# Attention heads of a decoder layer: steps by query tiles of both heads instead of query groups of one head

**Trace summary.** The page is one execution under the profiler, slowest core; times in us unless marked ns, Lnnn a source line. Parts: engine busy times, 40 slices in busy tenths (PEclk is TensorE's granted clock), DMA queues, the critical chain, the costliest instruction groups (busy, mean ns, idle before and its releaser), DMA issues. The chain is left out here.

```text
span 2132.2 us, 25951 instructions
## 1 busy us (share of the span) xinstructions
PE 2014.5 (94%) x9224; PEld 1643.4 (77%) x9224; DVE 1234.6 (58%) x1666; ACT 905.5 (42%) x1515; POOL 736.0 (35%) x490
## 2 busy tenths in 40 slices
PE   5899999999998999999989988697899999999998
PEld 4788888888887777778768767586688888888886
DVE  6855555555456366565565666435955655555555
ACT  5433333333335344544545545404533333333334
POOL 2656556530000241241241234401665656530000
PEclk9999999999999989989989986798999999999999
DMA  3443535458665010110110111512253543558663
GB/s 140 162 159 141 185 129 192 149 210 283 195 195 175 30 40 26 36 40 25 35 40 25 35 40 55 188 50 79 101 205 128 182 159 133 193 188 300 193 195 140
DMA packets 94304, 275.81 MB, mean 129 GB/s; under 512 B 10224, under 2 KB 14576, under 8 KB 88560
## 3 DMA queue, kind: packets, MB, share of 16 engines
q1 hardware_dynamic: 94192, 274.39, 37.7%
HBM read 189.94 MB, written 80.22 MB: 127 GB/s over the span
## 5 line engine op out<-in xcount | busy, mean ns | idle before, releaser
L703 PE MATMUL banks<-ffn_x_operands_hi 128*128 128x512 f32 x616 | 240.0, 390 | 0.0
L706 PE MATMUL banks<-ffn_x_operands_hi,ffn_x_operands_lo 128*128 128x512 f32 x616 | 239.9, 389 | 0.0
L705 PE MATMUL banks<-ffn_x_operands_lo,ffn_x_operands_hi 128*128 128x512 f32 x616 | 239.8, 389 | 0.0
L1216 DVE TENSOR_TENSOR heads_wt_lo<-banks,heads_wt_hi 128x512 fp32r<-128x512 f32 (+2 forms) x224 | 105.3, 495 | 189.8 <-ACT heads_wt_hi L1065 189.4
L965 POOL TENSOR_TENSOR w_lo<-w_raw,w_hi 128x1024 fp32r<-128x1024 f32 x22 | 52.5, 2386 | 384.6 <-ACT w_hi L1029 384.6
L1343 PE MATMUL banks<-first_hi,w_hi 128*128 128x512 f32 x384 | 164.5, 428 | 4.9 <-ACT heads_rot_in L1086 2.8
L958 POOL TENSOR_TENSOR scaled_rows<-scaled_rows,heads_stay 128x128 f32<-128x128 f32 (+3 forms) x64 | 90.0, 1412 | 220.1 <-DVE heads_stay L1175 220.1
L401 ACT ACTIVATE scaled_rows<-banks 128x512 f32<-128x512 f32 x132 | 78.6, 596 | 202.9 <-PE banks L690 202.9
L1065 ACT ACTIVATE heads_wt_hi<-banks 128x512 fp32r<-128x512 f32 (+2 forms) x224 | 93.2, 447 | 162.5 <-PE banks L1399 162.1
L516 DVE TENSOR_TENSOR scaled_rows<-banks,scaled_rows 128x512 f32<-128x512 f32 x132 | 91.1, 690 | 120.9 <-PE banks L690 74.3
L1344 PE MATMUL banks<-first_lo,w_hi 128*128 128x512 f32 x384 | 156.6, 408 | 0.0
(11 more groups left out here) (185 smaller groups left out, 5106.4 us busy)
## 6 DMA issues: line engine op xcount, KB each, us to landing
w_raw<-in_ffn_w_gate SPq DMA_DIRECT2D x22, 1024.0 KB, 6.9
ffn_up_raw<-in_ffn_w_up SPq DMA_DIRECT2D x22, 1024.0 KB, 6.0
ffn_down_raw<-in_ffn_w_down SPq DMA_DIRECT2D x22, 1024.0 KB, 5.0
down_operands<-ffn_down_raw SPq DMA_DIRECT2D x22, 1024.0 KB, 7.2
w_raw<-h_operands SPq DMA_DIRECT2D x52, 256.0 KB, 2.8
ffn_up_raw<-h_operands SPq DMA_DIRECT2D x52, 256.0 KB, 3.0
ffn_down_raw<-h_operands SPq DMA_DIRECT2D x50, 256.0 KB, 3.0
w_raw<-in_w_in SPq DMA_DIRECT2D x24, 512.0 KB, 4.2
```

Of the source, the lines that this page charges most:

```text
L703: pe.matmul(out, hi[:, 0, tok], hi[:, 1, :], start=(opens and c == 0), stop=False, skip_group_check=True)
L705: pe.matmul(out, hi[:, 0, tok], lo[:, 1, :], start=False, stop=False, skip_group_check=True)
L706: last = pe.matmul(out, lo[:, 0, tok], hi[:, 1, :], start=False, stop=(c == NP - 1), skip_group_check=True)
L1216: last = dve.tensor_tensor(dst, b.ps[:, bank, cols], hi.bitcast(F32), ALU.subtract)
```

**Old kernel.**

| what | before |
|---|---|
| time, median of 3 runs | 2137.63 us (2135.22 to 2137.99) |
| the profiled execution's own time | 2134.03 us |
| span of the profiled execution | 2132.2 us |
| TensorE (PE) busy in the span | 2014.5 us, 94% |
| VectorE (DVE), ScalarE (ACT), GpSimd (POOL) busy | 58%, 42%, 35% |
| granted TensorE clock, mean of the span | 0.959 |
| stretch 790 to 880 us (heads): PE, DVE, ACT busy | 86.76, 55.27, 46.71 of 90 us; clock 0.94 |
| stretch 1240 to 1330 us (last runs): PE, DVE, ACT busy | 78.92, 59.45, 48.39 of 90 us; clock 0.79 |

**Task.**

```python
def stick_breaking_attention(q, k, v):                 # 8 heads, strictly causal
    z = einsum('bhqd,bhkd->bhqk', q_blk, k) * scale
    log_beta = log_sigmoid(z)
    log_stay = where(mask, log_sigmoid(-z), 0.0)       # mask: key < query
    later = cumsum(log_stay, axis=3, reverse=True) - log_stay
    weights = where(mask, exp(log_beta + later), 0.0)
    return einsum('bhqk,bhkd->bhqd', weights, v)

def dilated_mixture_attention(q, k, v):                # 8 heads, rotary q and k
    # patterns (window, dilation) = (128,1), (512,4), (2048,16), each a softmax,
    # mixed by their denominators: one softmax of z plus the log of the count of patterns
...
def token_mixer(h, w_in, sb_out_norm, dil_out_norm, w_out):
    q_sb, k_sb, v_sb, q_dl, k_dl, v_dl = split(h @ w_in)
    o_sb, o_dl = stick_breaking_attention(...), dilated_mixture_attention(...)
    return concatenate([rmsnorm(o_sb), rmsnorm(o_dl)]) @ w_out
```

**Modification.** A step is now one query tile of 128 tokens of both heads, so that step s has s+1 key tiles for each head. The score matmuls of the two heads (64 rows each, the upper and the lower half of the array) are issued in turn into different banks. The causal mask is added by matmuls of 64 rows too (two halves for each head) instead of one of 128 rows. High and low part of the transposed weights lie side by side and go through one matmul of 256 columns with the values; three of the four quarters of its result are then added by two operations of VectorE instead of one. The scores of step s+1 stand behind the first transposed bank of step s, not ahead of it. The projection units are placed anew. A run has 20 transposed banks, as before.

```diff
-UNITS = ((1, 3), (0, 2, 2), (1, 0, 4, 3), (0, 3, 3, 0, 2), (2, 6), (0, 2, 2), (0, 3, 1, 1), (0, 2, 2, 2, 1))
+UNITS = ((2, 2), (2, 2), (2, 4, 2), (3, 2, 3), (2, 1, 3, 2), (2, 1, 3, 2), (2, 1, 3, 1, 0), (0, 0, 1, 0, 0))
...
+def turned_tiles(s, j):
+    return [(a, k) for a in range(2) for k in range(s + 1)][4 * j:4 * j + 4]
+def banks_of(s):
+    return (s + 2) // 2
...
-        wt_hi = sb("wt_hi", [P, TT, QG], F32R)
-        wt_lo = sb("wt_lo", [P, TT, QG], F32R)
+        wt = sb("wt", [P, 4, 4, 2, P], F32R)
...
             def values_out(it, kind, s):
...
-                dve.tensor_tensor(o_stage[rows, g * QG:(g + 1) * QG], b.ps[0:HEAD, BANK_PV, 0:QG], o_low[:, :],
-                                  ALU.add).then_inc(o_copied, 1)
+                dve.tensor_tensor(o_low[:, :, :], values[0:HEAD, :, 1, :], o_low[:, :, :], ALU.add
+                                  ).then_inc(o_low_sum, 1)
+                dve.wait_ge(o_low_sum, n)
+                dve.tensor_tensor(o_stage[:, :, s * P:(s + 1) * P], values[0:HEAD, :, 0, :], o_low[:, :, :], ALU.add
+                                  ).then_inc(o_copied, 1)
...
             def scores(it, kind, s):
...
-                for a in range(2):
...
-                        pe.matmul(out, q_hi[rows, qt], k_hi[rows, c0:c1], start=True, stop=False)
-                        if kind == SB_KIND and c1 == nk:
-                            pe.matmul(z[a][:, nk - P:nk], ident_r[:, :], neg_r[:, :], start=False, stop=False)
-                        pe.matmul(out, q_hi[rows, qt], k_lo[rows, c0:c1], start=False, stop=False)
-                        last = pe.matmul(out, q_lo[rows, qt], k_hi[rows, c0:c1], start=False, stop=True)
-                    last.then_inc(z_ready, 1)
+                heads = [slice(a * HEAD, (a + 1) * HEAD) for a in range(2)]
...
+                    for a, rows in enumerate(heads):
+                        pe.matmul(out[a], q_hi[rows, qt], k_hi[rows, c0:c1], start=True, stop=False)
+                    if kind == SB_KIND and c1 == nk:
+                        for half in range(2):
+                            for a, rows in enumerate(heads):
+                                pe.matmul(z_of(s, a)[:, nk - P:nk], mask_r[rows, 2 + half, :], mask_r[rows, half, :],
+                                          start=False, stop=False)
+                    for a, rows in enumerate(heads):
+                        pe.matmul(out[a], q_hi[rows, qt], k_lo[rows, c0:c1], start=False, stop=False)
+                    for a, rows in enumerate(heads):
+                        last = pe.matmul(out[a], q_lo[rows, qt], k_hi[rows, c0:c1], start=False, stop=True)
+                        if c1 == nk:
+                            last.then_inc(z_ready, 1)
...
             def weighted_values(it, kind, s, j, v_turn):
...
-                for kk in range(2):
...
-                    pe.matmul(out, v, wt_hi[:, part, cols], start=(k == 0), stop=False)
-                    last = pe.matmul(out, v, wt_lo[:, part, cols], start=False, stop=end)
+                for i, (a, k) in enumerate(turned_tiles(s, j)):
+                    last = pe.matmul(values[:, a, :, :], v_both[kind][:, k, a, :], wt[:, wt_slot(s, j), i, :, :],
+                                     start=(k == 0), stop=(k == s))
...
             def step(it, kind, s, proj=True, last=False):
...
-                if not (last and s == STEPS - 1):
-                    scores(nit, nkind, ns)
...
                     turn_weights(it, kind, s, j, proj)
+                    if j == 0 and not (last and s == STEPS - 1):
+                        scores(nit, nkind, ns)
                     values_behind(it, kind, s, j, 2)
```

More of the change, by code:

```diff
@@ L742, with ends_before, bank_count, wt_slot @@
 ROTATE_BEHIND = 1
-UNITS = ((1, 3), (0, 2, 2), (1, 0, 4, 3), (0, 3, 3, 0, 2), (2, 6), (0, 2, 2), (0, 3, 1, 1), (0, 2, 2, 2, 1))
+UNITS = ((2, 2), (2, 2), (2, 4, 2), (3, 2, 3), (2, 1, 3, 2), (2, 1, 3, 2), (2, 1, 3, 1, 0), (0, 0, 1, 0, 0))
 ENDS = {next(s for s in range(STEPS) if sum(map(sum, UNITS[:s + 1])) >= KT * (j + 1)): j for j in range(HALVES)}
-TURNS = 22
-def turn_index(s, j, v_turn):
[L752 to L765, removed]
+def ends_before(s, j):
+    return s in ENDS and units_between(s, j)[0] < KT * (ENDS[s] + 1) <= units_between(s, j)[1]
+def turned_tiles(s, j):
+    return [(a, k) for a in range(2) for k in range(s + 1)][4 * j:4 * j + 4]
+def banks_of(s):
+    return (s + 2) // 2
+def bank_count(s):
+    return sum(banks_of(u) for u in range(s))
+BANKS = bank_count(STEPS)
+TURNS = BANKS + 2
+def turn_index(s, j, v_turn):
+    return 1 + bank_count(s) + j + (v_turn and s == STEPS - 1)
+def wt_slot(s, j):
+    return (bank_count(s) + j) % 4
 def banks_back(it, kind, s, j, n):
@@ L776, in banks_back @@
             it, kind, s = (it, 0, STEPS - 1) if kind == 1 else (it - 1, 1, STEPS - 1)
-        j = s % 4
+        j = banks_of(s) - 1
     return it, kind, s, j - n
@@ L783, in values_done @@
     bank = banks_back(it, kind, s, j, 2)
-    return bank[:3] if bank and bank[3] == bank[2] % 4 else None
+    return bank[:3] if bank and bank[3] == banks_of(bank[2]) - 1 else None
 def v_turned_in(it, kind, s, project):
@@ L800, in units_between, with heads_block @@
     return start, start + UNITS[s][j]
-def heads_block(nc, b, sem, norm, w_in, neg_mask, log_count, cos, sin, o_dram, w_out, group_gain):
+def heads_block(nc, b, sem, norm, w_in, mask, log_count, cos, sin, o_dram, w_out, group_gain):
     with ExitStack() as ctx:
@@ L814, in heads_block @@
         log_count_sb = sb("log_count", [P, SEQ])
[L815 to L818 removed]
+        mask_f = sb("mask_f", [P, 4, P])
+        wt = sb("wt", [P, 4, 4, 2, P], F32R)
+        o_stage = sb("o_stage", [HEAD, 2, SEQ])
         w_raw, w_hi, w_lo = [b.w_raw[:, i, :, :] for i in range(2)], b.w_hi, b.w_lo
@@ L849, in heads_block @@
         out_w_hi_done, out_w_gained, out_w_split = (sem(f"out_w_{n}") for n in ("hi_done", "gained", "split"))
-        pv_ready, o_low_done, o_copied = sem("pv_ready"), sem("o_low_done"), sem("o_copied")
+        pv_ready, o_low_done, o_low_sum, o_copied = (
+            sem("pv_ready"), sem("o_low_done"), sem("o_low_sum"), sem("o_copied"))
         o_stored = [sem(f"o_stored{h}") for h in range(2)]
@@ L854, in heads_block, with n_keys, z_first, z_of @@
         BANK_PV, BANK_TURN, BANK_PROJ = 4, 5, 7
-        z = [b.ps[:, 2 * a:2 * a + 2, :].rearrange("p a c -> p (a c)") for a in range(2)]
+        z_banks = [b.ps[:, 2 * a:2 * a + 2, :].rearrange("p a c -> p (a c)") for a in range(2)]
+        values = b.ps[:, BANK_PV, :].rearrange("p (a n c) -> p a n c", a=2, n=2)
+        def n_keys(s):
+            return P * (s + 1)
+        def z_first(s):
+            return P if s == 4 else 0
+        def z_of(s, a):
+            return z_banks[a][:, z_first(s):z_first(s) + n_keys(s)]
         def first_bank(j):
@@ L893, in swap_halves, with store_part @@
                                      ).then_inc(rot_swapped, 16)
[L895 to L900, removed]
+            def store_part(it, kind, part):
+                cols = slice(part * HALF, (part + 1) * HALF)
+                sp.wait_ge(o_copied, 1 + STEPS * run(it, kind) + 4 * part + 4)
+                for head in range(2):
+                    first = address(sp, kind * GROUP + it * P + head * HEAD)
+                    sp.dma_start(o_dram[bass.ds(first, HEAD), cols], o_stage[:, head, cols]
+                                 ).then_inc(o_stored[part], 16)
             def one_run(it, kind, project=True, more=True):
@@ L918, in one_run @@
                         load_out_weights(f)
-                store_head(it, kind, 0)
+                store_part(it, kind, 0)
                 if more:
@@ L925, in one_run @@
                     load_out_weights(1)
-                store_head(it, kind, 1)
+                store_part(it, kind, 1)
             sp.sem_inc(w_split, 4)
@@ L935, in _ @@
             sp.wait_ge(b.x_stored, 16 * TT)
-            for dst, src in ((neg_f, neg_mask), (log_count_sb, log_count), (cos_sb, cos), (sin_sb, sin)):
-                sp.dma_start(dst[:, :], src[:, :]).then_inc(tables_loaded, 16)
+            for dst, src in ((mask_f[:, :, :], mask), (log_count_sb[:, :], log_count), (cos_sb[:, :], cos),
+                             (sin_sb[:, :], sin)):
+                sp.dma_start(dst, src).then_inc(tables_loaded, 16)
             load_weights(0, 1, Q)
             load_weights(0, 1, K)
-            sp.sem_inc(o_stored[0], 16)
-            sp.sem_inc(o_stored[1], 16)
+            sp.sem_inc(o_stored[0], 32)
+            sp.sem_inc(o_stored[1], 32)
             with sp.Fori(0, PAIRS - 1) as it:
@@ L947, in _ @@
             for h in range(2):
-                sp.wait_ge(o_stored[h], 16 * (2 * PAIRS + 1))
+                sp.wait_ge(o_stored[h], 32 * (2 * PAIRS + 1))
         @block.gpsimd
@@ L954, in products @@
                 for a in range(2):
-                    nk = P * (2 * (s % 4) + a + 1)
+                    nk = n_keys(s)
```

(101 more changed lines are left out.)

38 lines of the change are left out of this document (8 added, 30 removed).

**Forecast.** The heads' stretch was taken as bound by TensorE, busy about 87 of 90 us. Some 60 us off TensorE, less 20 us or so of waits, gave a net gain of about 40 us: 2095 us, 8 times in 10 within 2065 to 2132.

**Outcome.** Run time went up by 5.1%.

| | before | after |
|---|---|---|
| time, median | 2137.81 us (4 runs) | 2246.47 us (2245.34 to 2247.53, 4 runs) |
| ratio to before, 95% interval | | 1.0508 (1.049 to 1.0526) |
| span of the profiled execution | 2132.2 us | 2243.6 us |
| TensorE busy / not busy in it | 2014.5 / 117.7 us | 1978.9 / 264.7 us |
| mean granted clock | 0.959 | 0.941 |

The change costs 109 us. TensorE has 36 us less busy time and 147 us more in which it does nothing; 111 us is the difference of the spans.

A forecast was written before the change was run, and what follows sets the result against it.

The forecast's parts named there:

- the ring: Stick-breaking step at 1024 keys: a closed loop of scores, gates, scans and product, some 11 to 12 us against a mean 10.
- the term for what comes back: Last two or three steps of four runs: TensorE waits some 2 to 4 us in each, 20 us or so.
- the lower clock: TensorE idling in the long steps is granted a lower clock, 0.79 in the last stretch; no time of its own.
- score matmuls on the two halves run side by side: Scores, some 99 us of TensorE: the two heads' matmuls, issued in turn on the halves, save about 45 us.
- takes work off TensorE: Scores and masks together: some 60 us less TensorE work, while the value matmuls keep their columns.
- the rule that work taken off TensorE shows in the time: Heads' stretch: work taken off TensorE shows in the time as long as the chain of the weights stays hidden.
- an engine with slack: Merged values on VectorE: two additions for one cost 25 us of an engine that has slack.
- The other side named: Halves don't run side by side, only masks gain, loop with lower clock costs 40 us: 2160 us; slower had chance 0.13.
- the cheaper masks: Mask matmuls on TensorE: about 0.4 us for each of 64 full-height ones, 25 us saved; four small ones give back 7.

**Why the prediction was wrong.**

The forecast was 2095 us (2065 to 2132), faster with a chance of 0.83; the time is 2246.47 us against 2137.81.

**The main cause.** The scores of the next step were issued behind the first transposed bank of the current one. With that part alone put back, the changed kernel took 2113.1 us, 133 us less than with it. With that part alone added, the kernel before took 2270.4 us, 133 us more than without. Each step then waits for the whole chain of the step before it: scores, gates, scan or maximum, then transposes, then the next scores. With the scores at the head of the step that chain had run beside a full step of TensorE's work. This loop is called the ring below.

**The step that failed** is the term for what comes back: the long steps "will make TensorE wait, some 2 to 4 us in each of the last two or three steps of four runs, 20 us or so". The ring was seen, but priced at 20 us, at the low end of its own factors (2 to 4 us, two or three steps, four runs: 16 to 48 us); it measures 133 us. Three things were missed in it:
- What closes it. The forecast closed it over the stick-breaking weights. In the trace the wait for GpSimd's weights hardly moved (10.9 to 11.3 us). What grew most was the wait of the projections of the next run for their one bank, 4.9 to 112.2 us. The copy that frees this bank stands in ScalarE's order behind the rounding of the piece rotated before, that behind VectorE's rotation, and that behind the second scan. The new table of projection units puts two or three of them (three matmuls each) at the head of steps 0 to 6, ahead of the transposes and the late scores, so the scores wait for that copy as well. With the units moved off the head of steps 2 to 6 and the scores still late the kernel took 2153.0 us, 93 us less; with the scores at the head, moving the units was worth only 15 us (2113.1 to 2098.1 us). Without those units the late scores still cost 55 us (2098.1 to 2153.0 us). That is mainly a ring over the weights, as the forecast saw it, but it falls mostly on the dilated runs, which the forecast left out: the first of them grew from 64.5 to 76.2 us, the stick-breaking run ahead of it from 83.2 to 85.1 us. The forecast gave the placing of the units no term and never asked what a unit waits for.
- Where it works. It is not confined to the last two or three steps: in a step with 640 keys the distance from scores to scores was 16.4 us. And the dilated runs have it too. Measured, as the lengths above, from the copy of the second half of a run's values to the same copy of the next run, the first dilated run took 70.7 us before, 84.3 us after and 67.0 us with the scores put back, and the stick-breaking run ahead of it 87.0, 100.0 and 84.1 us.
- The clock. After a wait of 6.29 us the projection matmuls started 0.43 us apart instead of 0.23, at the lower of the two levels (1.2 in place of 2.4 GHz; granted clock 0.52 from 953.2 to 958.4 us). Between the changed kernel and the one with the scores put back, 85 us of the difference is idle time of TensorE and 49 us is longer busy time of the same 9224 matmuls, with the mean granted clock at 0.941 against 0.961. The forecast named the lower clock but gave it no term of its own.

**What held.** That score matmuls on the two halves run side by side, and that the change takes work off TensorE: with the scores at the head of the step its busy time was 1929.9 us against 2014.5 before, 85 us less where 60 were forecast. The Trainium skill, page "TensorE: Matmul & The Clock Gate", section "Part 3: Packing small matmuls — row/col tiling", says that matmuls placed on different tiles of the array run concurrently. The trace agrees: in the changed kernel two matmuls of 384 columns, one of each head, pass in 0.17 us.

**What also failed** is the rule that work taken off TensorE shows in the time. Of the 85 us, 25 reached the time with the scores at the head (2113.1 us); with the head units moved as well the busy time was 93 us less than before (1921.1 us), and 40 us reached the time (2098.1 us). That this lies near the forecast of 2095 us is luck: the ring is undone in that kernel, the saving is larger than forecast, and other waits take more of it. What didn't reach the time went into waits, first of them, with the scores at the head, 42.8 us for the copy out of the projection bank (2.8 us before). A smaller part is the second addition of the merged values: with it left out that kernel took 2102.6 us, 10.5 us less, though VectorE was called an engine with slack. It has slack on average, but both additions (0.41 us each) stand ahead of the second scan in its order.

**The other side named** in the forecast (the halves don't run side by side, and the ring costs 40 us, 2160 us) did not happen either: the halves did, and the ring cost three times as much.

**Open:** how much of the gain the running side by side is worth by itself, beside the cheaper masks, and why the projections still wait 58.8 us for their bank with the scores at the head, where it was 4.9 us before. The kernel meant to show the first issued one head's matmuls before the other's, took 2116.8 us against 2113.1, and still ran them side by side.

**What to carry to other kernels.**

Before an operation is moved behind a wait, follow the loop that this closes, through every engine's program order, and compare its length with a step's work; a wait that is small in the old order (4.9 us in all for the projections here) says nothing about the new one (112.2 us). A unit of filler work placed ahead of the operation that starts the next step's chain brings its own waits into that chain: ask what frees the bank it writes. Issue what starts the longest chain first, and let the filler stand behind it.

**What the runs showed of the hardware that was not expected.**

- Matmuls on different halves of the array ran side by side also when three of one head were issued before those of the other: six matmuls of 512 columns in 0.81 us, against 1.38 us at 0.23 us each; issued in turn, in the kernel that differs in this order alone, the same stretch took 0.80 us (941.11 to 941.91 us). The Trainium skill, page "TensorE: Matmul & The Clock Gate", section "The mechanism", says that matmuls start and end strictly in program order. By that rule the second head's first matmul would have had to start behind the third of the first; the start times in the trace do not agree, and the measurement decides.
- The cost of idling in clock: with the late scores alone added to the kernel before its span grew by 135.2 us (2132.2 to 2267.4 us); 66.7 us of it was idle time of TensorE (117.7 to 184.4 us) and 68.5 us longer busy time of the same matmuls (2014.5 to 2083.0 us), with the mean granted clock at 0.933 against 0.959.
